# A trunk of conv, attention and 8 experts on one core: high weight parts of the first piece first, last outputs by column halves, last squares on ScalarE

## What was changed

There are three parts. In the conv stage the loop over two column groups is written out on TensorE, and the first piece is done by `first_piece`: seven matmuls on zeros, then, as soon as the high part is there, the 32 matmuls that need only it, then the 16 that need the low part. In the last expert the last piece's down product is ordered by column halves, with a semaphore `y_ps` after the first half, and `combine` takes a column half of both token tiles where it took a token tile of both halves; two matmuls on zeros stand between the halves. In the last norm the sum is added up by a `tensor_tensor_reduce` with an accumulator, the negative mean follows from it, ScalarE squares with the mean as bias and adds up, and the centred rows go to `tok`; the batch-norm statistics and their aggregation are left out there.

```diff
--- before.py
+++ after.py
@@ -110,7 +110,7 @@
         idx = sb("idx", [P, 1], I32)
         wslot = sb("wslot", [P, 1])
         num = sb("num", [P, 3])
-        spare = sb("spare", [P, 3])
+        spare = sb("spare", [P, 4])
         sidx = sb("sidx", [P, 1], I32)
         arena = sb("arena", [P, 12288])
 
@@ -231,6 +231,7 @@
         ye_ok = sem("ye_ok")
         comb_ps, comb_ok = sem("comb_ps"), sem("comb_ok")
         fin_ok, stored = sem("fin_ok"), sem("stored")
+        y_ps, mean_ok = sem("y_ps"), sem("mean_ok")
         block = ctx.enter_context(nc.Block())
 
 
@@ -488,10 +489,12 @@
                     last = pe.transpose(banks(2 + 2 * t, 2)[:, k * P:(k + 1) * P], tok[:, t, k * P:(k + 1) * P], ident)
                 last.then_inc(xT_ps, 1)
 
-            def chan_cols(bank, phase, places, rnd=0, stage=None):
+            def chan_cols(bank, phase, places, rnd=0, stage=None, skip=0):
 
 
                 for q, n in enumerate(places):
+                    if q < skip:
+                        continue
                     hi, lo = (as_cols(w) for w in piece(phase, n, rnd))
                     if stage is not None and q == 0:
                         pe.matmul(ps[:, bank, :], zero[:, 0:P], zero[:], start=True, stop=False)
@@ -579,11 +582,36 @@
 
             pe.wait_ge(par_done, 1)
             pe.wait_ge(ch_low, HALF * TT)
-            with pe.Fori(0, NCA) as i:
+            def first_piece():
+
+
+                keep_warm(7)
+                pe.wait_ge(high_ok, 1)
+                hi, lo = as_cols(wh[:, 0, :]), as_cols(wl[:, 0, :])
+                pe.matmul(ps[:, 0, :], zero[:, 0:P], zero[:], start=True, stop=False)
+                for low in range(2):
+                    if low:
+                        pe.wait_ge(low_ok, 1)
+                    for i in range(QI // P):
+                        o = ps[:, 0, i * SEQ:(i + 1) * SEQ]
+                        c = slice(i * P, (i + 1) * P)
+                        for k in range(KD):
+                            if low:
+                                last = pe.matmul(o, lo[:, k, c], chh[:, k, :], start=False, stop=(k == KD - 1 and i == 1))
+                            else:
+                                pe.matmul(o, hi[:, k, c], chh[:, k, :], start=False, stop=False)
+                                pe.matmul(o, hi[:, k, c], chl[:, k, :], start=False, stop=False)
+                last.then_inc(pieces, 1)
+
+            for i in range(NCA):
                 for part, bank in enumerate((0, 6, 2)):
                     if part == 1:
                         pe.wait_ge(mixT_ok, i + 1)
-                    chan_cols(bank, conv_w, (2 * part, 2 * part + 1), i)
+                    if (i, part) == (0, 0):
+                        first_piece()
+                        chan_cols(bank, conv_w, (0, 1), 0, skip=1)
+                    else:
+                        chan_cols(bank, conv_w, (2 * part, 2 * part + 1), i)
                 pe.wait_ge(gate_sb, i * 2 + 1)
             pe.wait_ge(gate_sb, NCA * 2)
             for i in range(NCA):
@@ -760,13 +788,15 @@
                     last = pe.transpose(banks(2, 2)[:, k * P:(k + 1) * P], rows_in[:, k * P:(k + 1) * P], ident)
                 last.then_inc(xe_ps, 1)
 
-            def combine(t, bank=6):
-
-                for h in range(HALF):
+            def combine(h):
+
+                for t in range(TT):
+                    o = ps[:, 6 * (1 - t) + h, :]
                     b, d = back[:, t * P:(t + 1) * P], slice(h * BANK, (h + 1) * BANK)
-                    pe.matmul(ps[:, bank + h, :], b, yeh[:, d], start=True, stop=False)
-                    last = pe.matmul(ps[:, bank + h, :], b, yel[:, d], start=False, stop=True)
-                last.then_inc(comb_ps, 1)
+                    pe.matmul(o, b, yeh[:, d], start=True, stop=False)
+                    last = pe.matmul(o, b, yel[:, d], start=False, stop=True)
+                    if h == HALF - 1:
+                        last.then_inc(comb_ps, 1)
 
             def expert(j, e, final=False, late=False):
 
@@ -804,6 +834,15 @@
                     pe.wait_ge(ht_ok, j * NC + c + 1)
                     for q in pieces_of:
                         hi, lo = (as_rows(w) for w in piece(expert_w, AT["down", c] + q, j))
+                        if final and c == NC - 1 and q == 1:
+                            for h in range(HALF):
+                                d = slice(h * BANK, (h + 1) * BANK)
+                                for i in range(2):
+                                    b = slice((2 + i) * P, (3 + i) * P)
+                                    last = product(ps[:, 4 + h, :], (hTh[:, c % 2, b], hTl[:, c % 2, b]),
+                                                   (hi[:, i, d], lo[:, i, d]), False, i == 1)
+                                last.then_inc(y_ps if h == 0 else pieces, 1)
+                            continue
                         for i in range(2):
                             n = 2 * q + i
                             b = slice(n * P, (n + 1) * P)
@@ -844,10 +883,12 @@
                         row_numbers(j + 1, e + 1)
                 down(NC - 1)
                 if final:
-                    pe.wait_ge(ye_ok, 4 if late else 2)
                     pe.wait_ge(wT_ok, 2 if late else 1)
-                    combine(0)
-                    combine(1, 0)
+                    for h in range(HALF):
+                        if h:
+                            keep_warm(2)
+                        pe.wait_ge(ye_ok, (2 if late else 0) + h + 1)
+                        combine(h)
 
             pe.wait_ge(pick_ok, 1)
             gather(first=True)
@@ -1014,10 +1055,15 @@
                     round_xe(j + 2)
                     for n in range(2):
                         round_piece(expert_w, PER_EXPERT + n, j)
-                act.wait_ge(pieces, expert_w.done(PER_EXPERT, j))
+                if final:
+                    act.wait_ge(y_ps, 2 if late else 1)
+                else:
+                    act.wait_ge(pieces, expert_w.done(PER_EXPERT, j))
                 act.wait_ge(slot_ok, j + 1)
                 if final:
                     for h in range(HALF):
+                        if h:
+                            act.wait_ge(pieces, expert_w.done(PER_EXPERT, j))
                         act.activation(yeh[:, h * BANK:(h + 1) * BANK], ps[:, 4 + h, :], ACT.Copy,
                                        scale=wslot[:, 0:1]).then_inc(ye_high, 1)
                 else:
@@ -1054,8 +1100,10 @@
             with act.Else():
                 act.nop()
             for t in range(TT):
+                act.wait_ge(mean_ok, t + 1)
+                act.activation(rows_out, res[:, t, :], ACT.Square, bias=mv[:, t, 0:1], accum_out=mv[:, t, 1:2]).then_inc(var_ok, 1)
                 act.wait_ge(var_ok, TT * 3 + t + 1)
-                act.activation(mv[:, t, 2:3], mv[:, t, 1:2], ACT.Sqrt).then_inc(dev_ok, 1)
+                act.activation(mv[:, t, 2:3], mv[:, t, 1:2], ACT.Sqrt, scale=1.0 / D, bias=spare[:, 3:4]).then_inc(dev_ok, 1)
 
 
         @block.vector
@@ -1311,6 +1359,7 @@
             chain.link(last)
             chain.link(dve.tensor_scalar(spare[:, 1:2], token[:, 0:1], -1.0, None, ALU.mult))
             chain.link(dve.tensor_scalar(spare[:, 2:3], token[:, 0:1], float(SEQ), None, ALU.add))
+            dve.memset(spare[:, 3:4], EPS)
             dve.wait_ge(lexp_ok, 1)
             chain.link(dve.tensor_scalar(gate2[:, 3, :], gate2[:, 1, :], 1.0, None, ALU.add))
             chain.link(dve.reciprocal(gate2[:, 2, :], gate2[:, 3, :]))
@@ -1349,7 +1398,8 @@
 
                 dve.wait_ge(sum_back, 16 * (2 if late else 1))
                 dve.wait_ge(comb_ps, TT * late + t + 1)
-                return dve.tensor_tensor(res[:, t, :], banks(6 * (1 - t), 2), res[:, t, :], ALU.add).then_inc(comb_ok, 1)
+                dve.tensor_tensor_reduce(out=res[:, t, :], in0=banks(6 * (1 - t), 2), in1=res[:, t, :], scale=1.0, scalar=0.0,
+                                         op0=ALU.add, op1=ALU.add, accum_out=mv[:, t, 3:4]).then_inc(comb_ok, 1)
 
             def rest_ye(late):
                 for h in range(HALF):
@@ -1364,17 +1414,16 @@
                 for t in range(TT):
                     gathered(late, t)
                     dve.wait_ge(comb_ok, 1 + TT * late + t + 1)
-                    for h in range(HALF):
-                        last = half_rows(t, h)
-                    variance(t, last)
+                    dve.tensor_scalar(mv[:, t, 0:1], mv[:, t, 3:4], -1.0 / D, None, ALU.mult).then_inc(mean_ok, 1)
+                    dve.wait_ge(mean_ok, t + 1)
                     dve.wait_ge(gb_in, 32 * 4)
-                    chain.link(dve.scalar_tensor_tensor(out=res[:, t, :], in0=res[:, t, :], scalar=mv[:, t, 0:1],
-                                                        in1=gb[:, 0, :], op0=ALU.subtract, op1=ALU.mult))
+                    chain.link(dve.scalar_tensor_tensor(out=tok[:, t, :], in0=res[:, t, :], scalar=mv[:, t, 0:1],
```

(3 more changed lines are left out.)

## What the kernel has to compute

```python
def layer_norm(x, g, b):
    mu = mean(x); var = mean(square(x - mu))
    return (x - mu) * rsqrt(var + 1e-5) * g + b

def short_conv_mixer(x, w_in, conv_w, w_out):      # w_in: 1024 x 3072
    gate_b, gate_c, u = split(x @ w_in, 3)
    u = gate_c * u
    conv = sum(conv_w[k] * shifted(u, k) for k in range(3))
    return (gate_b * conv) @ w_out

def moe_swiglu(x, ...):
    for e in range(8):
        out += combine[:, e] * swiglu(x, w_gate[e], w_up[e], w_down[e])   # 1024 -> 3584 -> 1024
```

## Baseline

| | us |
|---|---|
| median of three runs | 1454.95 (1454.81 to 1454.97) |
| profiled execution | 1454.44, its span 1452.8 |
| PE busy | 1417.9 (98%) |
| DVE busy | 1138.1 (78%) |
| ACT busy | 902.2 (62%) |
| chain that ended last | PE 93%, DVE 5%, issue 1%, DMA 1% |
| mean granted TensorE clock | 0.993 |

### One profiled run, no edit

How to read it: one execution, slowest core, us unless ns; L and a number is a source line. 1 busy time by engine, 2 the same in 40 slices (tenths; PEclk the granted TensorE clock), 3 DMA queues, 4 the chain that set the end, 5 groups by cost and what they waited for, 6 DMA issues and landing times.

```text
span 1452.8 us, 18398 instructions
## 1 busy us (share of the span) xinstructions
PE 1417.9 (98%) x7672; PEld 1207.5 (83%) x7672; DVE 1138.1 (78%) x895; ACT 902.2 (62%) x632; POOL 30.4 (2%) x36
## 2 busy tenths in 40 slices
PE   8999999999999999999999999999999999999995
PEld 7988999989977788888888888888888888888884
DVE  3676545474468888888898888889889898888887
ACT  4334333333354677777777777777777777777773
POOL 1000000000000010000000000000000000000000
PEclk9999999999999999999999999999999999999998
DMA  9755555545532799999999999999999999999990
GB/s 332 263 175 174 174 182 194 176 161 185 176 115 105 275 351 398 382 393 388 378 377 386 372 367 394 381 355 395 386 353 396 386 374 373 394 374 370 395 392 35
DMA packets 209939, 444.25 MB, mean 306 GB/s; under 512 B 7068, under 2 KB 54580, under 8 KB 209828
## 3 DMA queue, kind: packets, MB, share of 16 engines
q1 hardware_dynamic: 205668, 427.01, 81.1%
q0 software_dynamic: 4192, 16.16, 3.8%
HBM read 436.32 MB, written 7.86 MB: 306 GB/s over the span
## 4 chain that ended last, share of the span: by engine, by line
PE 93%; DVE 5%; issue 1%; DMA 1%; ACT 0%; DVEq 0%; SPq 0%; ACTq 0%
PE ps L481 29%; PE ps L483 29%; PE ps L482 29%; PE ps L800 2%; PE ps L662 1%; PE ps L671 1%; PE ps L686 1%; DVE stats L1086 1%; DMA raw<-in_a_w_in_dram 1%; DVE tok L1103 1%; DVE tok L1098 0%; PE ps L760 0%; PE ps L475 0%; DVE res L1121 0%; DVE wl L1068 0%
## 5 line engine op out<-in xcount | busy, mean ns | idle before, releaser
L1068 DVE TENSOR_TENSOR wl<-raw,wh 128x2048 fp32r<-128x2048 f32 x357 | 816.4, 2290 | 255.4 <-ACT wh L878 254.9
L878 ACT CAST wh<-raw 128x2048 fp32r<-128x2048 f32 x357 | 682.0, 1914 | 338.1 <-PE ps L483 327.1
L481 PE MATMUL ps<-wh,parts 128*128 128x512 f32 x1476 | 582.7, 395 | 2.7 <-DVE parts L1253 1.3
L483 PE MATMUL ps<-wh,parts 128*128 128x512 f32 x1476 | 575.6, 390 | 0.0
L482 PE MATMUL ps<-wl,parts 128*128 128x512 f32 x1476 | 574.8, 389 | 0.0
L481 PEld LDWEIGHTS ps<-wh,parts 128*128 128x128 f32 x1476 | 277.2, 188 | 61.8 <-DVE wl L1068 3.7
L483 PEld LDWEIGHTS ps<-wh,parts 128*128 128x128 f32 x1476 | 277.0, 188 | 59.1
L482 PEld LDWEIGHTS ps<-wl,parts 128*128 128x128 f32 x1476 | 277.4, 188 | 55.4
L481 PE MATMUL ps<-chh,wh 128*128 128x256 f32 x704 | 200.7, 285 | 4.8 <-DVE wl L1068 4.4
L482 PE MATMUL ps<-chl,wh 128*128 128x256 f32 x704 | 200.1, 284 | 0.0
L483 PE MATMUL ps<-chh,wl 128*128 128x256 f32 x704 | 200.1, 284 | 0.0
(11 more groups left out here) (184 smaller groups left out, 552.8 us busy)
## 6 DMA issues: line engine op xcount, KB each, us to landing
raw<-in_moe_w_gate_dram SPq DMA_DIRECT2D x104, 1024.0 KB, 8.5
raw<-in_moe_w_up_dram SPq DMA_DIRECT2D x96, 1024.0 KB, 8.6
raw<-in_moe_w_down_dram SPq DMA_DIRECT2D x88, 1024.0 KB, 8.3
arena<-in_moe_w_down_dram SPq DMA_DIRECT2D x24, 1024.0 KB, 8.4
arena<-in_moe_w_up_dram SPq DMA_DIRECT2D x16, 1024.0 KB, 8.2
raw<-in_a_w_in_dram SPq DMA_DIRECT2D x12, 1024.0 KB, 12.5
raw<-in_kv_w_dram SPq DMA_DIRECT2D x12, 1024.0 KB, 5.1
raw<-in_ffn_w_gate_dram SPq DMA_DIRECT2D x11, 1024.0 KB, 5.3
```

Source lines behind the costliest of these rows:

```text
L481: pe.matmul(out, sh, mh, start=start, stop=False)
L483: return pe.matmul(out, sl, mh, start=False, stop=stop)
L878: act.copy(wh[:, phase.split(k), :], phase.raw(k)).then_inc(high_ok, 1)
L1068: dve.tensor_tensor(wl[:, s, :], phase.raw(k), wh[:, s, :].bitcast(F32), ALU.subtract).then_inc(low_ok, 1)
```

## Forecast, written ahead of the run

TensorE was taken to bound nearly the whole run (98% busy, 93% of the chain). The start's 4.2 us and the end's 2.9 sum to 7.1, giving 1447.8 us, 8 times in 10 between 1445.6 and 1450.6.

## On the chip

The kernel needs nearly the same time, 0.44% less.

| | before, us | changed, us |
|---|---|---|
| median | 1454.95 (six runs, 1454.79 to 1455.11) | 1448.19 (six runs, 1447.86 to 1450.01) |
| profiled execution | 1454.44, span 1452.8 | 1447.90, span 1446.2 |
| mean granted TensorE clock | 0.993 | 0.997 |

The ratio is 0.9956, with a 95% interval of 0.9943 to 0.9968: faster by 6.8 us. The profiled execution of the changed kernel is one of its faster ones.

The account below looks back on a forecast made before the run.

Parts of the forecast that it names:

- The start: First conv piece: high-part matmuls go first, with zero matmuls bridging the idle time; 4.2 us gained.
- the earlier first product: First conv piece: matmuls start at 12.4, when the high part is there, not 14.71; gains 2.3 us.
- the clock: First conv piece: TensorE's clock should stay up, so 4.8 us at half clock shrink by about 2.1.
- The reason given for the clock: Ahead of the first conv piece: zero matmuls bridging the idle time should keep TensorE's clock up; about 2.1 us.
- The loop written out: Conv stage on TensorE: writing out the loop over column groups should show nothing visible.
- The gain: After the first conv piece: TensorE is the limit from there on, so the 4.2 us should travel to the end.
- The slower way that the forecast named: Conv stage swallows the early gain; Square and Sqrt share no table, four 1.28 us loads: 1456.7 us; slower 0.02.
- The end: Last expert and last norm: 1.2 us from halves, 2.1 from two tiles, less 0.4 for a load; 2.9 us.
- the table load: Last norm on ScalarE: the 1.28 us load now meets the first square and takes back about 0.4 us.
- The column halves: Last expert: one 0.7 us subtraction and half the combining leave the path, one ScalarE half hides; about 1.2 us.
- The second tile: Last norm: statistics, aggregation and epsilon go, mean step and square root add about 0.6; gains 1.05 us.
- The first tile: Last norm: same 1.05 us gain per tile, with about 0.4 taken back by the load at the first square.

## Afterwards

### Why the forecast total held, and which of its terms were off

The main cause of the 6.8 us is the start: the first conv piece's products no longer wait for the low part of the weights, the first of them starting at 12.93 us where it started at 14.76, and run at full clock, 1.00 where it was 0.50. That moved the first norm stage, read at its first table load on ScalarE, 3.9 us forward, from 99.77 to 95.85 us, and the lead was still 3.92 us at 450 us. The end gave 1.9 us, and 0.8 us came from a clock fall in the router stage that happened in the profiled execution before (0.50 from 467 to 470 us) and not in the one after (1.00 from 461 to 473 us).

- **The start was forecast at 4.2 us** (2.3 for the earlier first product, 2.1 for the clock, less 0.2 for an extra matmul) and measured 3.9; with every profile of the old start set against every one of the new it is 3.4 to 4.3. Both halves are real. Zero matmuls across the idle stretch in the old order, with the first product at 14.63 us where it came at 14.76 before, brought little but the clock's part: the first norm stage came at 97.54 us, against 99.2 to 99.8 without and 95.5 to 95.9 with the whole change, and the kernel took 1452.10 us against 1454.49. The earlier product's part was a little short: the first product came at 12.93 us, where 12.4 was forecast. The high part was ready at 12.56, and the second half of the tokens had landed 0.8 us later than in the execution before (5.9 us after its issue, where it was 5.1), so the seven zero matmuls behind them, on the chain from 11.38 to 13.06, still stood in the products' way.
- **The reason given for the clock was wrong in part.** The forecast had the seven zero matmuls hold it. With only these left out of the changed kernel the clock stayed at 1.00 through 2.04 us of idle time and the kernel took 1447.94 us, no more than with them. Starting early shortens the idle stretch from 4.45 us, and in that execution this was enough.
- **The loop written out was forecast to show nothing**, and so it was: alone it measured a ratio of 0.9999 (0.9990 to 1.0008).
- **The gain was forecast to travel to the end**, and it does: with the new start alone the kernel took 1451.19 us against 1454.66. The slower way that the forecast named, a gain swallowed by the conv stage and four table loads on the last chain, did not come: one load stood there.
- **The end was forecast at 2.9 us and gave 1.9**; this is the term that was mis-sized. Its parts are read from the traces, and only the table load was tested by itself.
  - The column halves gave 1.0 (forecast 1.2). The subtraction on the path went from 1.41 to 0.75 us, as forecast. Of the combining's four matmuls ahead of the first tile's sum, two left the path, but the two zero matmuls took their place: the last subtraction ended at 1431.85 us, the chain has the zero matmuls until 1432.25 and the other two of the combining until 1432.73, and VectorE's wait went from 1.35 to 1.02 us only. Nor was a ScalarE half to be gained: before, ScalarE scaled both halves from 1435.14 to 1436.41 us, and the first subtraction began at 1435.86, so the second half (1435.73 to 1436.41) already ran beside it.
  - The second tile gave 1.08 (forecast 1.05).
  - The first tile should have gained 0.65 and lost 0.20. The forecast let the table load meet the first square and cost 0.4 us. But the square ran without a load, so the load came between it and the square root, where the whole of it is on the chain. With an unused square root placed in an earlier idle stretch of ScalarE, which took the load there, that tile took 4.66 us rather than 5.93: the load had cost 1.27 us, and without it the tile gains 1.07 on the 5.73 before, as the forecast had it for a tile.
- **The total came so close partly by luck.** The start and the end together fell short by 1.3 us of the 7.1, and the router stage gave 0.8 that no step had foreseen. Three other profiled executions with the same early start (the new start alone, the change without its seven zero matmuls, the change with the table load moved) had a clock fall in the first norm stage, to 0.50, 0.56 and 0.56 over 113 to 116 us, which the changed kernel's own profile did not have (1.00); the stage took about 1.56 us longer with it. Taken alone, the new start gained 3.5 us and the new end 2.15 (1452.51 us against 1454.66); the 1.1 us that their sum lacks is of the size of such a fall and within the intervals. Such falls are also the likely source of the changed kernel's spread from 1447.86 to 1450.01, which only their mean clocks (0.997 in the fastest, 0.995 in the slowest) speak for.

Around the load the trace shows no further wait: the square's last instruction, which reads its sum, ended at 1435.57 us, the load ran from 1435.58 to 1436.86, and the square root began at 1436.88. What decides here is the 1.27 us that the chain lost to the load, measured by moving it.

### What to carry to other kernels

When a product is a sum of terms whose operands become ready at different times, run the terms of the early operand first: here the first product started 1.83 us earlier (12.93 us, where it was 14.76), and with 2.04 us of idle time in place of 4.45 TensorE's clock stayed at 1.00 in the execution without the seven zero matmuls. When ScalarE gets a new function on the last chain, look which instruction the table load will stand in front of, and pull the load into an idle stretch with a use of that function that nothing depends on: here an unused square root took the load of 1.28 us, and the first tile went from 5.93 to 4.66 us. A median that moves by half a per cent should be taken apart by milestones in the two traces, since stages that the change did not touch gave or took 0.8 to 1.56 us here.

### What the runs showed of the hardware

Whether the clock falls after a stretch with little work differed between executions that do the same work there. In the windows below (stretch, busy time of PE, PEld, DVE, ACT, POOL, then granted clock, DMA share, GB/s) TensorE's busy time in the first norm stage is the same in both kernels to the hundredth; the changed kernel kept the clock,

```profile
110.00:112.00 2.00, 0.59 (x5) 0.36 (x4) 1.93 (x4) 0.18 (x1) 0.00 (x0) 1.00 0.00 0
112.00:114.00 2.00, 1.21 (x10) 0.84 (x8) 1.97 (x4) 0.79 (x2) 0.67 (x2) 1.00 0.00 0
114.00:116.00 2.00, 2.00 (x18) 1.98 (x17) 0.94 (x2) 2.00 (x2) 0.38 (x1) 1.00 0.73 225
```

and the changed kernel without its seven zero matmuls at the start lost it:

```profile
110.00:112.00 2.00, 0.59 (x5) 0.42 (x4) 1.93 (x4) 0.02 (x1) 0.00 (x0) 1.00 0.00 0
112.00:114.00 2.00, 1.21 (x9) 0.73 (x7) 1.96 (x4) 0.87 (x2) 0.83 (x2) 0.85 0.00 0
114.00:116.00 2.00, 2.00 (x10) 1.91 (x9) 0.78 (x2) 2.00 (x3) 0.22 (x1) 0.50 0.76 240
```

ScalarE's table loads stand at fixed places of the work. Those of the eight profiled executions show three stages where this happens. The table has the time of the first norm's load, and for each of the three stages the time from its first load to the next one, in us; the stretches between loads that are not listed, up to the experts, agreed to 0.03 us:

| kernel | to the first norm | first norm stage | second norm stage | router stage |
|---|---|---|---|---|
| before | 99.77 | 26.09 | 114.72 | 24.53 |
| changed | 95.85 | 26.11 | 114.71 | 23.74 |
| new start alone | 95.46 | 27.67 | 114.71 | 24.47 |
| loop written out alone | 99.25 | 26.09 | 116.22 | 23.75 |
| new end alone | 99.22 | 26.08 | 116.21 | 23.74 |
| changed, without the seven zero matmuls | 95.69 | 27.66 | 114.71 | 23.72 |
| changed, with the last table load moved | 95.62 | 27.65 | 114.72 | 23.73 |
| before, with zero matmuls in its first idle stretch | 97.54 | 26.10 | 114.71 | 24.52 |

A fall cost about 1.56, 1.51 or 0.8 us, by the stage. What decides whether it comes was not settled. In the router stage, where the kernels do the same work, the clock was 1.00 from 461 to 473 us in the changed kernel's execution, and 0.50 from 467 to 470 us in that of the kernel before.
